# Own tiles with the state update ahead of the mean square, and retention with one pair of output banks and four filler banks

**Trace summary.** The page is one execution under the profiler, slowest core; times in us unless marked ns, Lnnn a source line. Parts: engine busy times, 40 slices in busy tenths (PEclk is TensorE's granted clock), DMA queues, the critical chain, the costliest instruction groups (busy, mean ns, idle before and its releaser), DMA issues.

```text
span 1358.1 us, 23338 instructions; the slowest of 8 cores (1352.5 to 1358.1 us)
## 1 busy us (share of the span) xinstructions
PE 1210.0 (89%) x7548; PEld 612.8 (45%) x7548; DVE 719.3 (53%) x1512; ACT 650.4 (48%) x976; POOL 301.1 (22%) x331
## 2 busy tenths in 40 slices
PE   0999999999999997797678888996988989999998
PEld 0555555555555453345445444442434444444443
DVE  4355555555555743445565453454467656576433
ACT  3855555555555254454445555442565554555300
POOL 2211111111100021112122121423134425343110
PEclk9999999999999998898999999999899999999999
DMA  9984444455550145105000027430030000003156
GB/s 185 156 134 63 63 63 63 63 74 70 74 75 6 47 91 112 47 16 78 2 1 1 1 40 126 68 61 0 1 63 1 1 1 1 1 1 63 62 184 250
DMA packets 37189, 81.88 MB, mean 60 GB/s; under 512 B 3408, under 2 KB 6736, under 8 KB 37072
## 3 DMA queue, kind: packets, MB, share of 16 engines
q0 software_dynamic: 29008, 52.50, 26.2%
q1 hardware_dynamic: 8064, 27.89, 6.1%
HBM read 124.48 MB, written 8.39 MB: 98 GB/s over the span
## 4 chain that ended last, share of the span: by engine, by line
PE 75%; DVE 9%; issue 6%; ACT 6%; DMA 2%; POOL 2%; DVEq 0%; ACTq 0%; POOLq 0%
PE ps_all L417 14%; PE ps_all L406 13%; PE ps_all L1173 4%; PE ps_all L1651 4%; PE ps_all L1361 4%; PE ps_all L593 4%; PE ps_all L1396 4%; PE ps_all L1387 4%; PE ps_all L395 4%; PE ps_all L835 3%; PE ps_all L821 3%; PE ps_all L1378 3%; PE ps_all L1208 2%; PE ps_all L813 2%; DMA arena<-x 2%
## 5 line engine op out<-in xcount | busy, mean ns | idle before, releaser
L417 PE MATMUL ps_all<-arena 128*128 128x512 bf16 x896 | 213.3, 381 | 8.8 <-ACT arena L283 8.8
L406 PE MATMUL ps_all<-arena 128*128 128x512 bf16 x896 | 210.9, 379 | 0.0
L283 ACT ACTIVATE arena<-ps_all 128x1024 bf16<-128x1024 bf16 x112 | 114.7, 1024 | 188.9 <-PE ps_all L395 188.0
L349 DVE TENSOR_TENSOR arena<-ps_all,arena 128x512 bf16<-128x512 f32 x112 | 77.4, 691 | 193.7 <-PE ps_all L417 193.7
L417 PEld LDWEIGHTS ps_all<-arena 128*128 128x128 bf16 x896 | 87.6, 98 | 113.6 <-issue 10.7
L246 POOL DMA_DIRECT2D arena<-x x112 | 59.4, 533 | 335.8 <-ACT arena L264 333.2
L264 ACT ACTIVATE arena<-arena 128x1024 bf16<-128x1024 bf16 x112 | 117.6, 1050 | 9.2 <-DMA arena<-x 9.1
L406 PEld LDWEIGHTS ps_all<-arena 128*128 128x128 bf16 x896 | 83.2, 98 | 80.9 <-issue 0.2
L1419 ACT ACTIVATE arena<-ps_all 128x1024 bf16<-128x1024 f32 x96 | 97.6, 1021 | 28.6 <-PE ps_all L1332 28.4
L593 PE MATMUL ps_all<-arena 128*128 128x512 bf16 x384 | 96.4, 406 | 3.1 <-ACT arena L449 3.1
L395 PE MATMUL ps_all<-arena 128*128 128x128 bf16 x896 | 69.3, 221 | 21.7 <-ACT arena L264 21.7
(11 more groups left out here) (166 smaller groups left out, 1839.2 us busy)
## 6 DMA issues: line engine op xcount, KB each, us to landing
arena<-x POOLq DMA_DIRECT2D x112, 256.0 KB, 9.1
arena<-x SPq DMA_DIRECT2D x34, 512.0 KB, 4.5
arena<-w_in POOLq DMA_DIRECT2D x4, 2048.0 KB, 17.5
out<-arena SPq DMA_DIRECT2D x16, 512.0 KB, 3.5
arena<-w_in POOLq DMA_DIRECT2D x3, 1024.0 KB, 12.7
arena<-w_in POOLq DMA_DIRECT2D x1, 3072.0 KB, 26.2
arena<-w_in POOLq DMA_DIRECT2D x8, 256.0 KB, 10.2
arena<-w_ret_o POOLq DMA_DIRECT2D x1, 2048.0 KB, 19.4
```

What stands on the lines that cost most here:

```text
L283: e.activation(out=xT[t % 3], in_=tpb[t % 2], func=AF.Copy).then_inc(a_xt, 1)
L406: o = e.matmul(banks[PS_J[u % 3]], lhsT=xr[s % RX][:, 128 * b:128 * (b + 1)], rhs=kp[s % RK], start=(j == 0), stop=(j == 7))
L417: o = e.matmul(banks[PS_K[s % 2]], lhsT=xT[s % 3][:, k, :], rhs=w_kg[:, k, :], start=(k == 0), stop=(k == 7))
```

**Old kernel.**

- time, median of 3 runs: 1361.29 us (1359.88 to 1451.52)
- profiled execution, its own time: 1359.63 us
- span of the slowest core (core 7): 1358.1 us (cores: 1352.5 to 1358.1)
- TensorE matmul busy: 1210.0 us (89%)
- VectorE busy: 719.3 us (53%)
- ScalarE busy: 650.4 us (48%)
- GpSimd busy: 301.1 us (22%)
- granted TensorE clock, mean of a core: 0.978 to 0.983

**Reference program.**

```python
h = rmsnorm(x, norm_g)
rq, rk, rv, rg, aq, ak, av, ag, mr, ma = split(h @ w_in)
ret = group_norm(bidir_retention(rq, rk * 128**-0.5, rv, log_decay))  # 4 heads, dk 128, dv 256
y_r = (silu(rg) * ret) @ w_ret_o
att = window_attention(rmsnorm(aq), rmsnorm(ak), av, sink)
y_a = (silu(ag) * att) @ w_attn_o
out = x + (sigmoid(mr) * y_r + sigmoid(ma) * y_a) @ w_out

def retention_dir(q, k, v, log_gamma):         # one direction, chunks of C = 128
    intra = ((q @ k.T) * decay_intra) @ v
    kv = (k * k_dec).T @ v                      # per chunk: dk x dv
    state = state * gamma**C + kv               # carried over the chunks
    cross = (q * q_dec) @ previous_state
    return intra + cross
```

**Change tried.** In the own tiles VectorE runs the update of the backward state ahead of the mean square of a later tile, and its part of the decay table is moved one tile on. In retention the outputs of every tile go to one pair of banks (4, 5) and wait for the group norm of the tile before; the fillers rotate over four banks (0, 1, 6, 7) and wait for the read of the fourth filler back; and TensorE runs the second half of the next tile's key-value product behind the outputs. VectorE's order in retention is as before. The stage behind waits for the last reader of each bank.

```diff
--- before.py
+++ after.py
@@ -524,11 +524,11 @@
                 second_values(q - 1)
             if q + 2 < NI:
                 own_normalise(e, q + 2)
+            update(q - 3)
             if q + 3 < NI:
                 own_mean_square(e, q + 3)
-            update(q - 3)
-            if 6 <= q < 10:
-                h = q - 6
+            if 7 <= q < 11:
+                h = q - 7
                 e.wait_ge(a_td, h + 1)
                 e.tensor_tensor(out=tD[0], in0=tD[0], in1=ctab[:, 6, :], op=ALU.mult)
                 e.tensor_tensor(out=tD[1], in0=tD[1], in1=ctab[:, 7, :], op=ALU.mult).then_inc(v_tm, 1)
@@ -648,7 +648,8 @@
     rs = A(47.75, 16, F32)
     nmr = A(47.8125, 16, F32)
     PS_SC, PS_KV = 2, 3
-    PS_O = [[4, 5], [6, 7]]
+    PS_O = [4, 5]
+    PS_R = [0, 1, 6, 7]
     d_wro = sem("d_wro")
     t_kq, a_kq, t_q, a_q, v_q = sem("t_kq"), sem("a_kq"), sem("t_q"), sem("a_q"), sem("v_q")
     a_pf, p_kf, t_kv, t_sc, v_su, v_at = sem("a_pf"), sem("p_kf"), sem("t_kv"), sem("t_sc"), sem("v_su"), sem("v_at")
@@ -697,7 +698,7 @@
     r_place = {g: u for u, g in enumerate(r_order)}
 
     def r_bank(g):
-        return r_place[g] % 2
+        return PS_R[r_place[g] % 4]
 
     def r_seq(kind, i):
 
@@ -705,10 +706,17 @@
 
     def r_free(e, g):
 
-        if r_place[g] < 2:
+        u = r_place[g]
+        if u < 2:
             e.wait_ge(a_ht, NI)
-            return
-        kind, i = r_order[r_place[g] - 2]
+        elif u < 4:
+            e.wait_ge(v_bsu, LAST)
+        else:
+            r_read(e, r_order[u - 4])
+
+    def r_read(e, g):
+
+        kind, i = g
         if kind == "kt":
             e.wait_ge(a_kq, r_seq(kind, i) + 1)
         elif kind == "z":
@@ -719,6 +727,10 @@
             e.wait_ge(v_rg, i + 1)
         else:
             e.wait_ge(a_ro, i + 1)
+
+    def r_last(e, bank):
+
+        r_read(e, [g for g in r_order if r_bank(g) == bank][-1])
 
     def pe_ret(e):
         def kv(n, half):
@@ -751,12 +763,10 @@
             e.wait_ge(v_q, 2 * (n // 2) + 2)
             if n == 0:
                 e.wait_ge(a_bpb, NOWN)
-            if n == 1:
-                e.wait_ge(v_bsu, LAST)
-            if n >= 2:
-                e.wait_ge(a_tn, n - 1)
+            if n >= 1:
+                e.wait_ge(a_tn, n)
             for h in range(4):
-                bank = banks[PS_O[n % 2][h // 2]][:, 256 * (h % 2):256 * (h % 2 + 1)]
+                bank = banks[PS_O[h // 2]][:, 256 * (h % 2):256 * (h % 2 + 1)]
                 vsl = slice(256 * h, 256 * (h + 1))
                 e.matmul(bank, lhsT=ATb[n % 2][:, h, :], rhs=v_tok[:, n, vsl], start=True, stop=False)
                 e.matmul(bank, lhsT=qfT[n // 2 % 2][:, h, n % 2, :], rhs=Pfb[n % 2][:, vsl], start=False, stop=False)
@@ -778,9 +788,9 @@
                     pe_ret_out(e, g[1], banks[r_bank(g)])
                 else:
                     pe_ret_filler(e, g)
+            outputs(i)
             if i + 1 < NOWN:
                 kv(i + 1, 1)
-            outputs(i)
             for g in FB[i]:
                 if g[0] == "ro":
                     r_free(e, g)
@@ -878,7 +888,7 @@
                 e.wait_ge(t_z, n)
             for h in range(4):
                 o = e.activation(out=tn[:, 256 * h:256 * (h + 1)],
-                                 in_=banks[PS_O[n % 2][h // 2]][:, 256 * (h % 2):256 * (h % 2 + 1)],
+                                 in_=banks[PS_O[h // 2]][:, 256 * (h % 2):256 * (h % 2 + 1)],
                                  func=AF.Identity, scale=rs[:, h:h + 1], bias=nmr[:, h:h + 1])
             o.then_inc(a_tn, 1)
 
@@ -954,7 +964,7 @@
             for h in range(4):
                 e.wait_ge(t_o, 4 * n + (h | 1) + 1)
                 e.bn_stats(out=st[:, h, :],
-                           in_=banks[PS_O[n % 2][h // 2]][:, 256 * (h % 2):256 * (h % 2 + 1)]).then_inc(v_st, 1)
+                           in_=banks[PS_O[h // 2]][:, 256 * (h % 2):256 * (h % 2 + 1)]).then_inc(v_st, 1)
             if n >= 1:
                 e.wait_ge(v_nmr, n)
             for h in range(4):
@@ -1143,7 +1153,7 @@
     def filler_free(e, g):
 
         if place[g] < 2:
-            e.wait_ge(a_tn, NOWN)
+            r_last(e, PS_G[place[g]])
             return
         kind, i = order[place[g] - 2]
         if kind == "q":
@@ -1200,8 +1210,9 @@
                     e.wait_ge(v_su, 2 * LAST)
                 elif s == 2:
                     pe_ret_filler(e, ("z", LAST))
-                    e.wait_ge(a_z, NOWN)
-                    e.wait_ge(a_ro, 24)
+                    r_last(e, 0)
+                elif s == 3:
+                    r_last(e, 1)
                 elif s >= 4:
                     e.wait_ge(v_kn, s - 3)
                 for k in range(8):
@@ -1212,6 +1223,8 @@
                 e.wait_ge(v_kn, x + 1)
                 if x >= 2:
                     e.wait_ge(v_kt, x - 1)
+                else:
+                    e.wait_ge(a_tn, NOWN)
                 for c in range(2):
                     o = e.transpose(out=bank_bf(4 + x % 2)[:, c, :], in_=kn[x % 2][:, 128 * c:128 * (c + 1)],
                                     identity=ident)
```

**Outcome.** Run time went down by 3.9%.

The changed kernel takes 1307.41 us against 1360.59 us before; the ratio is 0.9612, 95% interval 0.959 to 0.9634. The profiled execution took 1307.78 us. Single executions of either kernel took some 90 to 140 us longer, with cores of one die at a lower clock, and the ratios leave such executions out.

What follows compares the result with a forecast made beforehand. TensorE, busy 89% of the span, was taken to bound both changed stretches; 1361.3 less 17 (own tiles) less 25 (retention) gave 1319 us. The forecast was put at 1321 us, range 1307 to 1341.

Steps and rivals of the forecast that it cites:

- The gain can only come out of TensorE's idle time: Both changed stretches: TensorE, busy 89% of the span, bounds them, so only its idle time there can yield gain.
- The wait in the own tiles comes from the mean square that stands ahead of the state update: Own tiles, line 605: 21.9 us in 12 waits trace to the mean square ahead of the update; gain 17 us.
- The keys' scaling on GpSimd then sets the end, 0.4 us a tile, 5 us: Own tiles: the remaining chain through GpSimd's key scaling ends about 0.4 us after TensorE arrives, 5 us over twelve tiles.
- Four filler banks take the fillers' waits away: Retention: four filler banks and the later key-value half remove most of about 44 us of waits; retention gains 25 us.
- One pair of output banks makes the outputs wait for the group norm, 0.6 us in twelve tiles and 2.6 in three: Retention: outputs wait for the previous tile's group norm, 0.6 us in twelve tiles, 2.6 in three; 19 us with small waits.
- The later key-value half takes away its 10.3 us wait: Retention, line 941: running the key-value half behind the outputs takes away most of its 10.3 us wait for the state update.
- The way to the slower side: Retention: statistics and group norm delay each tile's outputs some 5 us, 80 us against 42 gained, about 1395 us.

**Why the prediction held, and where its reasons did not.**

**The main cause.** The change took TensorE's waits out of two stretches in which TensorE sets the pace. The stretch in which a core projects its own 16 tiles and builds their backward state (the own tiles) became 22.5 us shorter (137.1 to 114.6): 14.3 us of waits and 8.2 us because TensorE's clock no longer fell. Retention became 30.1 us shorter (225.5 to 195.4): 24.0 us of waits and 6.1 us of busy time. Together that is 52.6 us, and the kernel gained 53.2 (1360.59 to 1307.41). With the retention part of the change alone, and the order in the own tiles as before, the kernel took 1329.15 us beside 1359.73: 30.6 us from retention, and the rest from the own tiles.

The forecast was 1321 us, 1307 to 1341; the time lies 0.4 us inside the lower end of that range. TensorE's busy time, which the forecast took as given, fell by 14.3 us; that the time still lay inside is partly luck.

**"The gain can only come out of TensorE's idle time": a miss, and the main reason why the time was better than the 1321 us forecast.** The forecast priced waits alone, 42 us, and lay near in them (38.3 measured); it put a change in TensorE's busy time at nothing. TensorE's busy time fell by 14.3 us too, for the same matmuls. In the own tiles that is the clock. TensorE stood idle for 3.6 to 4.1 us in each of four tiles before the change, and between 520 and 565 us the granted clock was 0.78, a mix of the levels 1.2 and 2.4 GHz; after the change it was 1.00 there. With 64 matmuls whose results nobody uses put into those four waits of the kernel before, the clock of the own tiles rose from 0.91 to 0.99. The profiled execution took 1353.4 us instead of about 1361, and the 20 cores of its four executions that had a mean clock of 0.986 or more took 1345.8 to 1351.8 us, against 1352.3 to 1360.8 us for the cores of the kernel before. This run shows idle time itself to be the cause of the low clock. By the Trainium skill, page "TensorE: Matmul & The Clock Gate", section "What's actually happening", TensorE's default is the throttled clock and activity releases it; the trace agrees, with 0.78 where the waits stood and 1.00 once they were filled. In retention the clock was 0.97 both times. There the number of TensorE's waits fell from 48 to 19, and a block of eight matmuls takes 1.89 us when it starts anew and 1.73 us when it follows on another (sixteen take 3.62): 29 times 0.16 us is an estimate of 4.6 of the 6.1 us. No run separated that.

**"The wait in the own tiles comes from the mean square that stands ahead of the state update": a link of the chain, not the whole.** The 21.9 us that TensorE waited before the product of scaled keys and values were read as twelve alike waits. Four of them were 3.6 to 4.1 us, 15.9 us in all, and stood in the tiles that build the decay table: VectorE waited there for ScalarE's exponentials, which stood behind the copy of the updated state, and the values that TensorE needed were copied behind this. Moving only VectorE's part of the table by a tile, with the update still behind the mean square, brought the four waits to 1.7 to 2.1 us and the kernel to 1344.70 us, 15 to 16 us less (ratio 0.9883). Moving only the update ahead of the mean square let the copy and the exponentials start sooner: the four waits fell to 1.89 us and the kernel took 1343.58 us, 16 us less (0.988). Had the mean square been the only cause, this would have taken them to 0.6 us. Either alone brings the clock back to 0.99 or 1.00, so each alone gives about 16 of the 22 us that both give. The forecast's own term was 17 us; the waits gave 14.3.

**"The keys' scaling on GpSimd then sets the end, 0.4 us a tile, 5 us": right for half of the tiles.** GpSimd's scaling of the keys is now the releaser of six waits, 4.1 us; with six others, of 0.5 to 1.1 us, that end otherwise, the product of keys and values waits 7.6 us in all.

**"Four filler banks take the fillers' waits away": right.** Fillers are the projections and transposes that TensorE runs between a tile's own products. Of TensorE's waits before the gate, query and output projections of retention, 27.9 us, nothing is left. With two filler banks and all else as changed, the kernel took 1348.73 us, 41 us more, and retention 238.3 us, 13 us more than before the change: the one pair of output banks is a loss that the filler banks pay for.

**"One pair of output banks makes the outputs wait for the group norm, 0.6 us in twelve tiles and 2.6 in three": right.** Measured: 15.7 us in 14 waits. Three are 2.2 to 2.3 us; the others are 0.24 to 1.2 us, but for one of 1.7. All of retention's remaining waits are 21 us, forecast as 19.

**"The later key-value half takes away its 10.3 us wait": a wait that moves.** This is the wait of the second half of the key-value product for the state update. With that half back ahead of the outputs, and all else as changed, the kernel took 1310.55 us, 3 us more, with overlapping intervals (ratios to before 0.9613 to 0.9641 and 0.959 to 0.9634). Its wait came back (12.6 us), but the outputs waited 11.2 us less for the group norm at the same place. What the later half is worth is about 3 us or less, and may be nothing.

**The way to the slower side**, group norms late by 5 us a tile, did not come about: the longest such wait was 2.3 us. Its sum was off as well, as 80 us added against 42 gained would be 1399 us and not 1395.

**What to carry to other kernels.**

Split a line's waits by instance before giving them a cause: a few long ones among many short ones point to what only those tiles do, here a table built in idle corners that sat ahead of a copy TensorE needed. Two waits that end at the same place are paid once, so taking one away brings the other. Give banks to the products whose readers are late: here two more filler banks were worth 41 us, and of the 30.2 us that fillers waited before, 20.8 ended with VectorE's read, which follows ScalarE's read of the same bank. And where TensorE idles long enough for its clock to fall, price the clock beside the wait: in the own tiles 8 us on top of 14.

**What was not expected of the hardware.**

Idle time that is filled with useless work can pay for itself. In the kernel before, the four long waits of the own tiles were filled with 64 matmuls (13.8 us of work), and the stretch became 7.4 us shorter, since the clock stayed up (0.99 instead of 0.91). The kernel's gain of some 8 us is that of its cores with a mean clock of 0.986 or more. With waits of 3.6 to 4.1 us left in four tiles the stretch had a clock of 0.91, with waits of 1.89 us there 1.00. In retention of the changed kernel, behind two of the three waits of 2.2 to 2.3 us, the output matmuls took 0.42 us instead of 0.27; behind the third they took 0.27, and no run tells what made that difference. Between 520 and 565 us the projection's 128x512 matmuls took up to 634 ns each before the change, and 379 ns after it.
